# Rows of layer 1 and keys of the recurrence transposed by DMA, and all memories prepared in the first two iterations

### What does this kernel compute?

```python
def layer_norm(x, g, b):
    mu, var = mean(x, -1), mean((x - mu)**2, -1)
    return (x - mu) * lax.rsqrt(var + LN_EPS) * g + b

def mem_cross_attn(zq, mem_k, mem_v):           # 4 heads of 128, 256 memory tokens
    s = jnp.einsum('bshd,bmhd->bhsm', q, mem_k) * (XA_DH ** -0.5)
    p = jax.nn.softmax(s, axis=-1)
    return jnp.einsum('bhsm,bmhd->bshd', p, mem_v)

kv = layer_norm(mem, mem_ln_g, mem_ln_b) @ w_mem_kv       # (32, 256, 1024)
for layer in range(2):                                    # x: (32, 2048, 1024)
    z = x @ w_in[layer]                                   # (32, 2048, 4608)
    za, zb, zc, zg, zx = jnp.split(z, [1024, 2048, 3072, 4096], axis=-1)
    if layer == 0:
        mix = hgrn2_mixer(za, zb, zc, zg, lb, norm_w)     # gated recurrence, 8 heads of 128
    else:
        mix = short_conv_mixer(za, zb, zc, zg, conv_w)    # zb * conv3(zc * zh) * silu(gate)
    xa = mem_cross_attn(zx, mem_k, mem_v)
    y = jnp.concatenate([mix, xa], axis=-1) @ w_out[layer]
    x = layer_norm(DN_ALPHA * x + y, ln_g[layer], ln_b[layer])
```

### What was edited?

The four transposes of 128 rows on TensorE and their copies on VectorE go; the SyncE queue issues a DMA transpose of each tile of 128 rows, from a bf16 tile (two of them in place of four) into one of two tiles `xTb`. From unit 24 on the keys are transposed by DMA too, straight from `ktb` to `ktok`; units 0 to 23 keep TensorE and VectorE. The keys and values of all four memories stay in SBUF: those of sequence 0 are made as before, and those of sequences 1 to 3 in steps 11 to 14, from rows that are loaded and normalised one tile a step from step 2 on; the projection weights are taken once for all three. To find room, memory tiles share space with tiles that are used later, and the casts of weights turn through 8 staging tiles in the first 8 steps, then through 5, then through 3.

```diff
+KEYS_BY_DMA = 24
...
-        early = 0
+        early = late = 0
         for s in range(self.nsteps):
-            self.cast_list += self.unit_casts(s)
+            self.cast_list += self.unit_casts(s) + self.other_casts(s)
             if s < 8:
-                self.cast_list += self.other_casts(s)
                 early = len(self.cast_list)
-            else:
-                self.cast_list += self.other_casts(s)
+            if s < 20:
+                late = len(self.cast_list)
         self.cast_no = {part: f for f, part in enumerate(self.cast_list)}
 
         self.stage_of, self.stage_turn, self.stage_before = [], [], []
         last, turns = {}, {}
         for f in range(len(self.cast_list)):
-            t = (0, 1, 2, 3, 4)[f % 5] if f < early else (0, 1, 5, 6, 7)[f % 5]
+            if f < early:
+                t = (0, 1, 5, 6, 7, 2, 3, 4)[f % 8]
+            elif f < late:
+                t = (0, 1, 5, 6, 7)[f % 5]
+            else:
+                t = (0, 1, 7)[f % 3]
             self.stage_of.append(t)
             self.stage_before.append(last.get(t))
...
@@ -163,24 +172,34 @@
 
     def memory_parts(self, s):
 
-        it, j = divmod(s, 8)
-        if it == 0 and 2 <= j <= 5:
-            return [("k", 0, j - 2), ("w", 0, j - 2)]
-        sq = (it + 1) // self.nsub
-        if it >= 1 and (it + 1) % self.nsub == 0 and sq < self.nseq and j >= 4:
-            return [("k", sq, j - 4), ("w", sq, j - 4)]
+        if 2 <= s <= 5:
+            return [("k", 0, s - 2), ("w", 0, s - 2)]
+        if 11 <= s <= 14 and self.nseq > 1:
+            return [("k", 1, s - 11), ("w", 1, s - 11)]
         return []
+
+    def part_groups(self, part):
+        return range(1, len(self.groups)) if part[1] else (0,)
+
+    def group_of(self, sq):
+        return (sq + 1) // 2
 
     def memory_rows(self, s, after=0):
 
         s -= after
         if s == 0:
-            return (0, 1)
-        for half, at in enumerate((s - 6, s - 9)):
-            it = at // 8
-            if at % 8 == 0 and it >= 0 and (it + 2) % self.nsub == 0 and 1 <= (it + 2) // self.nsub < self.nseq:
-                return ((it + 2) // self.nsub, half)
+            return 1
+        if 3 <= s and s - 1 < self.mtiles:
+            return s - 1
         return None
+
+    def memory_columns(self, n):
+
+        return self.memT[0][:, :, n * 128:(n + 1) * 128] if n < 2 else self.memT[1][:, :, (n - 2) * 128:(n - 1) * 128]
+
+    def group_columns(self, g):
+        a, b = self.groups[g]
+        return self.memT[0] if g == 0 else self.memT[1][:, :, (a - 1) * 256:(b - 1) * 256]
 
     def out_pieces(self, s):
 
...
-    k.KT = [k.sb(es, f"KT{i}", [128, 4, 256], BF16) for i in range(2)]
-    k.VV = [k.sb(es, f"VV{i}", [128, 2, 512], BF16) for i in range(2)]
...
-    k.xbb = [k.sb(es, f"xbb{i}", [128, D], BF16) for i in range(4)]
+    k.xTb = [k.sb(es, f"xTb{i}", [128, 8, ST], BF16) for i in range(2)]
+    k.xbb = [k.sb(es, f"xbb{i}", [128, D], BF16) for i in range(2)]
     k.xres = [k.sb(es, f"xres{i}", [128, D], F32) for i in range(NRES)]
-    k.cats = {n: k.sb(es, "cat_" + n, [128, c, ST], BF16) for n, c in CAT_SLOTS.items()}
-    k.stage = [k.lng[1], k.lnb[1]] + k.xres + [k.mlg, k.mlb, k.mt]
+    k.cats = {n: k.sb(es, "cat_" + n, [128, CAT_SLOTS[n], ST], BF16) for n in ("h", "x0")}
+    late = k.sb(es, "cat_late", [128, CAT_SLOTS["c"] + CAT_SLOTS["x1"], ST], BF16)
+    k.cats["c"], k.cats["x1"] = late[:, 0:CAT_SLOTS["c"], :], late[:, CAT_SLOTS["c"]:, :]
+    k.stg = k.sb(es, "stg", [128, D], F32)
+    k.bounce = k.sb(es, "bounce", [128, D], BF16)
+    k.stage = [k.lng[1][:], k.lnb[1][:]] + [t[:] for t in k.xres]
+    k.stage += [k.xTb[1][:, 4 * i:4 * i + 4, :].rearrange("p a f -> p (a f)").bitcast(F32) for i in range(2)] + [k.stg[:]]
 
     k.thf = k.sb(es, "thf", [128, ST], F32)
     k.qf = k.sb(es, "qf", [128, ST], F32)
...
+    k.zaf, k.bcp = k.zab[:, 0:ST], k.zab[:, ST:2 * ST]
     k.ub = k.sb(es, "ub", [128, ST + 2], F32)
-    k.sg = k.sb(es, "sg", [128, ST], F32)
-    k.cv = k.sb(es, "cv", [128, ST], F32)
+    k.sgcv = k.sb(es, "sgcv", [128, 2 * ST], F32)
+    k.sg, k.cv = k.sgcv[:, 0:ST], k.sgcv[:, ST:2 * ST]
+
+    k.mlg, k.mlb = k.zab[:, :], k.sgcv[:, :]
+    k.mtb = k.ub[:, 0:ST].bitcast(BF16)
+    k.memT = [k.xTb[0][:, 0:4, :].rearrange("p a f -> p (a f)").rearrange("p (k f) -> p k f", k=8),
+              late[:, 0:12, :].rearrange("p a f -> p (a f)").rearrange("p (k f) -> p k f", k=8)]
+    k.mt = [late[:, 12:16, :].rearrange("p a f -> p (a f)").bitcast(F32), k.xTb[0][:, 4:8, :].rearrange("p a f -> p (a f)").bitcast(F32)]
 
     k.qx = k.sb(es, "qx", [128, ST], BF16)
...
@@ -420,41 +446,47 @@
                 mm = T.matmul(p[:, cs], lhsT=xT[:, kc, cs], rhs=wp[:, kc, :], start=(kc == 0), stop=(kc == 7))
         mm.then_inc(full, 1)
 
-    def memory_transposes(sq, mc):
-        p, full = open_bank("E", "mt", sq, mc)
+    def memory_transposes(n):
+        p, full = open_bank("E", "mt", n)
         pe.wait_ge(S["ident"], 1)
-        pe.wait_ge(S["mtb"], 2 * sq + mc + 1)
...
         pb = p[:].bitcast(BF16).rearrange("p (k t) -> p k t", k=8)
         for kc in range(8):
             mm = T.transpose(out=pb[:, kc, :], in_=k.mtb[:, kc * 128:(kc + 1) * 128], identity=k.ident[:])
         mm.then_inc(full, 1)
 
     def memory_keys(part):
-        p, full = open_bank(None, *part)
         wp = weights(part)
-        pe.wait_ge(*k.drained("mt", part[1], 1))
-        for kc in range(8):
-            mm = T.matmul(p[:, 0:256], lhsT=wp[:, kc, :], rhs=k.memT[:, kc, :], start=(kc == 0), stop=(kc == 7))
-        mm.then_inc(full, 1)
+        for g in k.part_groups(part):
+            cols = k.group_columns(g)
+            n = cols.shape[2]
+            p, full = open_bank(None, "kk", g, part[2])
+            pe.wait_ge(*k.drained("mt", 2 * k.groups[g][1] - 1))
+            for kc in range(8):
+                mm = T.matmul(p[:, 0:n], lhsT=wp[:, kc, :], rhs=cols[:, kc, :], start=(kc == 0), stop=(kc == 7))
+            mm.then_inc(full, 1)
 
     def memory_values(part):
-        p, full = open_bank(None, *part)
         wp = weights(part)
-        pe.wait_ge(*k.drained("mt", part[1], 1))
-        for mc in range(2):
-            cs = slice(mc * 128, (mc + 1) * 128)
-            for kc in range(8):
-                mm = T.matmul(p[:, cs], lhsT=k.memT[:, kc, cs], rhs=wp[:, kc, :], start=(kc == 0), stop=(kc == 7))
-        mm.then_inc(full, 1)
+        for g in k.part_groups(part):
+            cols = k.group_columns(g)
+            p, full = open_bank(None, "ww", g, part[2])
+            pe.wait_ge(*k.drained("mt", 2 * k.groups[g][1] - 1))
+            for mc in range(cols.shape[2] // 128):
+                cs = slice(mc * 128, (mc + 1) * 128)
+                for kc in range(8):
+                    mm = T.matmul(p[:, cs], lhsT=cols[:, kc, cs], rhs=wp[:, kc, :], start=(kc == 0), stop=(kc == 7))
+            mm.then_inc(full, 1)
 
     def unit_scores(u):
-        p, full = open_bank("E", "kt", u)
         pe.wait_ge(S["ktb"], u + 1)
-        pb = p[:].bitcast(BF16)
-        for c in range(4):
-            cs = slice(c * 128, (c + 1) * 128)
-            mm = T.transpose(out=pb[:, cs], in_=k.ktb[:, cs], identity=k.ident[:])
-        mm.then_inc(full, 1)
+        if u < KEYS_BY_DMA:
+            p, full = open_bank("E", "kt", u)
+            pb = p[:].bitcast(BF16)
+            for c in range(4):
+                cs = slice(c * 128, (c + 1) * 128)
+                mm = T.transpose(out=pb[:, cs], in_=k.ktb[:, cs], identity=k.ident[:])
+            mm.then_inc(full, 1)
         p, full = open_bank("F", "sc", u)
         pe.wait_ge(S["qtb"], u + 1)
         for c in range(4):
@@ -464,7 +496,10 @@
 
     def unit_state(u):
         p, full = open_bank("G", "ds", u)
-        pe.wait_ge(*k.drained("kt", u))
+        if u < KEYS_BY_DMA:
+            pe.wait_ge(*k.drained("kt", u))
+        else:
+            pe.wait_ge(S["ktok"], 16 * (u - KEYS_BY_DMA + 1))
         pe.wait_ge(*k.drained("v", u))
...
-    def transposes(sb, tt):
-
-        p, full = open_bank("E", "yt", sb, tt)
-        pe.wait_ge(S["xbb"], 4 * sb + tt + 1)
-        pb = p[:].bitcast(BF16).rearrange("p (k t) -> p k t", k=8)
-        for kc in range(8):
-            mm = T.transpose(out=pb[:, kc, :], in_=k.xbb[tt][:, kc * 128:(kc + 1) * 128], identity=k.ident[:])
-        mm.then_inc(full, 1)
-
     for s in range(k.nsteps):
         it, j = divmod(s, 8)
         u, v = s, s - 14
         unit, ends, conv = k.has_unit(u), k.has_unit(u - 1), k.has_unit(v)
-        fresh = j == 6 and 0 <= it - 1 < k.nsb
         read, tile = k.memory_read(s), k.out_tile(s)
         xT = k.xTa[it % 2]
         if unit and it > 0:
             pe.wait_ge(S[f"x_in{it % 2}"], 16 * ((it + 1) // 2))
-        if fresh:
-            transposes(it - 1, 0)
         if unit:
             project((0, u, 1), xT)
-        if fresh:
-            transposes(it - 1, 1)
         if unit:
             project((0, u, 0), xT)
```

(205 more changed lines are left out.)

45 lines of the change are left out of this document (16 added, 29 removed).

### What does the profiler show before the change?

The page is one execution under the profiler, slowest core; times in us unless marked ns, Lnnn a source line. Parts: engine busy times, 40 slices in busy tenths (PEclk is TensorE's granted clock), DMA queues, the critical chain, the costliest instruction groups (busy, mean ns, idle before and its releaser), DMA issues.

```text
span 3300.3 us, 65803 instructions; the slowest of 8 cores (3283.7 to 3300.3 us)
## 1 busy us (share of the span) xinstructions
PE 3117.7 (94%) x19776; PEld 1633.2 (49%) x19776; DVE 2338.3 (71%) x4336; ACT 1887.6 (57%) x2947; POOL 602.5 (18%) x711
## 2 busy tenths in 40 slices
PE   5777989999999999999999999999999999999997
PEld 2443445455555555455555555455555555555443
DVE  5566677767777777777777777776777777777665
ACT  4654655655556565655656656565565656566523
POOL 5424331111111111211111111121111111111121
PEclk8888999999999999999999999999999999999999
DMA  8979786566646565565655656466565556555552
GB/s 254 272 217 289 257 255 200 179 191 195 190 150 192 179 193 185 190 178 164 201 179 182 199 173 200 146 192 194 184 192 187 164 179 189 188 176 192 169 189 99
DMA packets 291796, 635.57 MB, mean 193 GB/s; under 512 B 27776, under 2 KB 44160, under 8 KB 291456
## 3 DMA queue, kind: packets, MB, share of 16 engines
q1 hardware_dynamic: 274768, 614.59, 57.7%
q0 software_dynamic: 16688, 16.78, 3.7%
HBM read 553.67 MB, written 94.37 MB: 196 GB/s over the span
## 4 chain that ended last, share of the span: by engine, by line
PE 77%; DVE 6%; DMA 5%; issue 5%; ACT 4%; POOL 2%; SPq 1%; DVEq 0%; ACTq 0%; POOLq 0%
PE pbB L410 11%; PE pbA L410 11%; PE pbC L410 10%; PE pbD L410 10%; PE pbA L522 5%; PE pbB L522 5%; PE pbC L522 5%; PE pbD L522 4%; DMA wo<-woutB 2%; PE pbE L503 2%; PE pbF L507 2%; PE pbA L420 2%; PE pbD L420 1%; PE pbC L420 1%; DMA lng<-w_in 1%
## 5 line engine op out<-in xcount | busy, mean ns | idle before, releaser
L1040 POOL TENSOR_TENSOR lnmv<-lnmv,mhalf 128x1 f32<-128x1 f32 x128 | 184.0, 1438 | 1623.5 <-DVE lnmv L947 1623.5
L410 PE MATMUL pbA<-xTb,wp 128*128 128x512 bf16 x1152 | 273.8, 381 | 0.0
L410 PE MATMUL pbB<-xTb,wp 128*128 128x512 bf16 x1152 | 273.7, 381 | 0.0
L410 PE MATMUL pbD<-xTb,wp 128*128 128x512 bf16 x1152 | 272.1, 379 | 0.0
L410 PE MATMUL pbC<-xTb,wp 128*128 128x512 bf16 x1152 | 272.1, 379 | 0.0
L410 PE MATMUL pbA<-xTa,wp 128*128 128x512 bf16 x920 | 227.3, 391 | 25.4 <-DMA xTa<-xt 21.4
L980 DVE TENSOR_TENSOR cat_c<-sg,cv 128x512 bf16<-128x512 f32 x128 | 106.4, 831 | 201.3 <-POOL sg L1058 199.8
L1058 POOL TENSOR_TENSOR sg<-zaf,sg 128x512 f32<-128x512 f32 x128 | 163.9, 1281 | 314.1 <-ACT sg L733 311.3
L956 DVE SCALAR_TENSOR_TENSOR xres<-xres,lnmv,lnb 128x1024 f32<-128x1024 f32 x128 | 166.6, 1301 | 75.9 <-POOL lnmv L1040 75.7
L410 PE MATMUL pbD<-xTa,wp 128*128 128x512 bf16 x880 | 211.3, 384 | 8.8 <-DMA wp<-winB 5.7
L410 PE MATMUL pbC<-xTa,wp 128*128 128x512 bf16 x904 | 215.6, 382 | 0.0
(11 more groups left out here) (212 smaller groups left out, 6619.8 us busy)
## 6 DMA issues: line engine op xcount, KB each, us to landing
wp<-winB SPq DMA_DIRECT2D x1044, 256.0 KB, 3.4
wo<-woutB SPq DMA_DIRECT2D x116, 768.0 KB, 8.3
xres<-x SPq DMA_DIRECT2D x128, 512.0 KB, 5.0
x<-xres SPq DMA_DIRECT2D x64, 512.0 KB, 4.2
y<-xres SPq DMA_DIRECT2D x64, 512.0 KB, 4.1
winB<-wp SPq DMA_DIRECT2D x72, 256.0 KB, 9.8
xTa<-xt POOLq DMA_DIRECT2D x15, 1024.0 KB, 14.8
lnb<-w_in SPq DMA_DIRECT2D x24, 512.0 KB, 9.3
```

The lines of the kernel that those rows point to most:

```text
L410: mm = T.matmul(p[:], lhsT=wp[:, kc, :], rhs=xT[:, kc, :], start=(kc == 0), stop=(kc == 7))
L1040: P.tensor_tensor(out=mv[:, 2:3], in0=mv[:, 1:2], in1=k.mhalf[:], op=ALU.pow).then_inc(S["lnrstd"], 1)
```

### How long did it take before?

| | |
|---|---|
| time before, median of 3 runs | 3346.6 us (3302.35 to 3417.5) |
| the profiled execution's own time | 3301.33 us |
| its span (slowest core) | 3300.3 us |
| cores | 3283.7 to 3300.3 us |
| mean granted TensorE clock | 0.982 to 0.984 |
| TensorE (PE) busy | 3117.7 us, 94% |
| VectorE (DVE) busy | 2338.3 us, 71% |
| ScalarE (ACT) busy | 1887.6 us, 57% |
| GpSimd (POOL) busy | 602.5 us, 18% |
| packets of the SyncE queue | 57.7% of 16 DMA engines' span |
| chain that ended last | PE 77%, DVE 6%, DMA 5%, issue 5%, ACT 4% |

### Did it help?

Change in run time: -0.36%.

The changed kernel takes 0.9964 of the time before, 95% interval 0.9951 to 0.9977: some 12 us less. The sum of the prediction had given 85 us less, and the time named, 3225 us, some 76. The profiled execution took 3295.92 us against 3301.33 us. (In some executions the cores of a die have a lower clock for much of the time and take 3% to 17% longer; the ratios leave these out, and the experiment with one memory had no others, so that only the cores of the other die are read there.)

What follows compares the result with a forecast made beforehand. TensorE was taken as the bound (PE busy 94% of the span). 55 + 45 + 10 - 25 = 85 us off 3301 us gives about 3216 us; named, given the spread of times, 3225 us, range 3165 to 3320 us.

Steps and rivals of the forecast that it cites:

- 55 us of TensorE work: On PE: 512 row transposes (40.4 us) and 416 key transposes (40.3 us) removed, 55 us of these 81 counted for overlap.
- the failed step on the stall: First projection of layer 1: 7 us of room for the last row tile, stall 1 to 2 us in 16 blocks, 25 us.
- The strongest way to the other side: Row DMA transposes take 15 us, not 5: 16 blocks stall 10 us or more, near 3390 us; over 2% slower has 0.13.
- The second failed step: PE's waits around the transposes go: 32.3 us for ktok, 16.1 for xTb, some 16 ahead of the transposes; 45 us counted.
- The keys' DMA transposes are hidden: Key tile ready at 1609.5 us, wanted some 16 us later in the next step, so its transposition should be hidden.
- The third failed step: Memory work of three sequences moves from the full steps into the start, where PE idles: about 10 us gained.
- the 10 of the sum: Gain of about 10 us from moving three sequences' memory work out of the full steps into the start.

Runs made afterwards that it cites:

- the experiment with one memory: Changed kernel without keys and values of the memories of sequences 1 to 3, all reading sequence 0's: slowest core 3280.4 us against 3287.6 us.

### Why was the prediction wrong?

The sum was 85 us less: 55 us of TensorE work and 45 us of waits that go with the transposes, and 10 us net from memory work moved into the start, less 25 us for stalls on the DMA transposes. Some 12 us came. Times below are medians over the cores where nothing else is said; the start lasts to VectorE's write of `ktb` in unit 24, the middle from there to that of unit 127.

**The main cause is the failed step on the stall: 53 us were lost where 25 had been allowed.** It was argued that SyncE has 7 us from the issue of the last row tile to PE's need, so that 1 to 2 us would be lost in a block. The room was read right: in the changed kernel SyncE issued such a tile at 1696.78 us, and PE ran out of work at 1703.65 us. The transfer was not: the transpose of the last tile of a block, behind weight loads and a store in the same queue, took a median of 9.7 us to land. On the slowest core PE waited 38.3 us in 13 waits. With seven of them (2.66 to 4.1 us long) the granted clock fell to 0.5, the 1.2 GHz level, for 3.4 us; with three as long (3.18 to 3.65 us) it did not. This stretch of the changed kernel comes right after a wait of 2.69 us (the last columns are granted clock, DMA share and GB/s):

```profile
1517.60:1521.00 3.40, 3.40 (x10) 1.21 (x9) 0.71 (x1) 1.18 (x2) 0.00 (x0) 0.50 0.24 77
```

That step took 27.7 us: 23.2, the wait, and some 1.7 us for 3.4 us at half the clock. Issuing each row transpose one step earlier, with nothing else changed, cut these waits to 2.0 us. The middle fell from 2445.5 to 2392.1 us, which is the 53 us, and the ratio from 0.9964 to 0.9789. The strongest way to the other side had named this mechanism, with 10 us a block; 4 us a block were measured.

The Trainium skill, "DMA: Bandwidth & Descriptors", in "Latency and other measured facts", gives 261 GB/s as the effective bandwidth of a DMA transpose with a non-contiguous middle dimension, and some 350 to 400 GB/s for the contiguous case. By it, as an estimate, the 256 KB of a row tile would take 1.0 us or less. No run here shows that: even the fastest landing was 3.0 us after its issue, the median 5.6 to 6.3 us.

What counted here was what stood ahead in the queue. With early issue, the first two tiles of the last block had no transfer of SyncE in flight ahead of them and landed after 3.1 us; the last tiles of the blocks, behind four loads of 768 KB and more, took a median of 11.4 us.

**The second failed step is the 45 us of waits.** With the early issue the middle takes 2392.1 us, against 2498.3 us before: 106 us less. Not all of that belongs to the transposes. Before, most iterations took 190 to 191 us, but the three that made a memory 201 to 202 us, and two of those ahead of them 194 to 195 us; with early issue all take 185.5 to 185.8 us. So some 40 us of the 106 are memory work that left the middle. The transposes gave the other 66 us, with the 7 us at the end 73, where 100 had been counted. The work itself was sized right, by an estimate from the steps: a step falls from 23.41 to 23.18 us by the keys, and a step that holds one row tile on TensorE again takes 0.45 us more (23.63 us), which makes 53 us for 104 units and 64 tiles, where 55 had been counted. So only some 20 us of waits went. The 45 us had been counted from totals of the whole run, 65 us, of which 21 lay in the first 500 us. The lengths of the steps before say more; here the score matmuls begin around a row transpose:

```profile
1647.21 0.39 PE L462 MATMUL pbF<-qtb,ktb 128*128 128x128 bf16 x4
1672.87 0.38 PE L462 MATMUL pbF<-qtb,ktb 128*128 128x128 bf16 x4
1697.17 0.39 PE L462 MATMUL pbF<-qtb,ktb 128*128 128x128 bf16 x4
```

These two steps take 25.7 and 24.3 us, 3.2 us more than two of 23.4 us. That is 50 us in 16 blocks for the rows, work and waits together; with the keys' 24 us it comes next to the 73 us measured. The keys' DMA transposes are hidden, as forecast: PE waits for none of them.

**The third failed step is the start.** It was argued that PE idles there, so that memory work moved into it comes cheap. The start became 45 us longer instead (548.5 to 593.9 us), and the work did not fill the idle time: PE was busy for 452 us of it in place of 433, and idle for 138 us in place of 116. Many of PE's waits there end with short chains through ScalarE and VectorE, and the rows of six memory tiles go through these two engines in the same steps. One wait is new, for ScalarE's copy of the transposed memory rows (slowest core):

```profile
PE pbE L540 <- ACT cat_late L632: 14.9, 3, 5.9
```

Leaving the three memories out, with early issue in both kernels, brought unit 24 from 593.6 to 564.8 us: 29 of the 45 us, about two thirds of it PE's busy time (454 to 434 us) and a third its idle time (141 to 130 us). So the move of the memories gave 40 us in the middle and took 29 at the start. These 11 us lie next to the 10 of the sum, but no such costs had been worked out: that the term came out is luck. Putting the row transposes back on TensorE, spread over three steps, brought unit 24 from 593.9 to 578.7 us: 15 us, nearly all of it idle time of PE (138 to 124 us). Five staging tiles instead of eight brought 2. The second DMA transpose of all is a likely part of those 15 us: it comes behind write-backs of weights, and holds SyncE, which stages the next weights, for 21.67 us; a wait of PE of 13.7 us, up to 301.1 us, follows.

```profile
259.75 1.13 SPq L1178 DMA_DIRECT2D woutB<-wo  x2
...
261.81 21.67 SPq L1237 DMA_TRANSPOSE xTb<-xbb  x1
```

With early issue, which leaves the first blocks as they are, a hold of 21.95 us and a wait of 13.4 us stand in the same place; with the rows on TensorE no issue there held SyncE for more than 6.4 us, and the longest wait was 5.9 us. That link was not tried by itself.

The sum, by medians of the cores: 106 us gained in the middle and 7 at the end, 53 given back to stalls and the lowered clock, 45 lost at the start: 14 us less before rounding, beside the 12 us of the ratio. Against the 85 us, the transposes gave 27 us less than counted, the stalls cost 28 us more than allowed, the memories gave 1 us more, and 17 us were lost at the start by what the sum had no term for.

It stays open how much of the start could be kept with the memories made later, since their tiles share space with later ones. It is also open why leaving the memories out saves less in total than the 29 us at the start: 7 us in the changed kernel (3287.6 to 3280.4 us), and with early issue some 12 us (0.9789 to 0.9752, intervals that overlap). A part stands in longer waits for output weights, 20.0 in place of 7.3 us on the slowest core.

### What carries over to other kernels?

A transfer on an in-order queue has two starts: when its data is ready and when the issuing program comes to it; read both from the timeline before counting the room it has, and time its landing behind what stands ahead. Read what a wait costs from how much longer the steps are that hold it, not by adding up waits of the whole run. Before paying for a faster path, spread the slow one: the TensorE transposes, spread over three steps instead of all in one, gave 0.9803 of the time before, against 0.9789 for well-timed DMA transposes, too close to tell apart. Idle time in the start of a kernel is free only if the moved work stays off the chains that the idle engine waits for.

### What did the runs show of the hardware?

How long the issue of a DMA transpose holds the queue went with what stood ahead: 1.2 us for the keys (median). With early issue it was 1.2 us for the first three row tiles of a block (median), behind loads of 256 and 512 KB, and 6.4 us for the last one, behind four loads of 768 KB and more. Behind write-backs, two of them of 1.5 MB, it was 21.67 us. A transpose of 128 KB landed 2.6 to 3.0 us after its issue (medians), one of 256 KB 3.0 to 27.6 us after it.
